# Filter spectra from sums over even and odd lags, with scalings and low parts of the first norm on GpSimd

## The diff under test

The lags are sorted into even and odd ones (rows of the filter network, of the decay and of the lag matrices). One matmul over the even lags and one over the odd lags, for 128 frequencies, replace two times two matmuls for 256; ScalarE copies the odd sum out of PSUM, and VectorE makes sum and difference of the two, which are the spectra of the 128 frequencies and of their mirrored ones. The transform matrices of the convolution take their frequencies in the same, mirrored order. The sums of absolute values are accumulated over the four parts in PSUM with 16 matmuls of 128 columns instead of 4 of 512, then turned by one transpose instead of four; the matmul that collected them into one row is gone, and the tap of the bias is made in four pieces. The bias rows are all loaded ahead. The spread of the norm is copied from PSUM to SBUF; GpSimd scales tiles 8 to 15 and makes the low parts of tiles 0 to 11. The shifts of tiles 0 to 7 go in pairs at ticks 14, 15, 16 and 18, and the high split of the first weight tile moves from tick 20 to 21.

```diff
+    parity = np.concatenate([np.arange(0, L, 2), np.arange(1, L, 2)])
+    mirrored = np.concatenate([theta[:, :P], theta[:, :P - 1:-1]], axis=1)
...
+    angle = (t * theta[:, :P])[parity]
+    lag = np.concatenate([np.cos(angle), np.sin(angle)], axis=1).reshape(2, P, 2 * P).transpose(1, 0, 2)
+    centred = pairs(np.cos(tau * mirrored), np.sin(tau * mirrored))
+    c["lag"] = np.ascontiguousarray(lag.reshape(P, 2 * 2 * P)).astype(f32)
...
-    b.hybias = put("hybias", "C", 10 * K, [1, 512])
-    b.lag = put("lag", "EX", 4 * K, [P, 2, 512])
+    b.hybias = put("hybias", "C", 10 * K, [P, 4, P])
+    b.lag = put("lag", "EX", 4 * K, [P, 2, 256])
...
-FILTER_TICK = (1, 6, 11, 16)
-STAGE_TICK = (0, 2, 3, 4)
+FILTER_TICKS = ((1, 3, 4, 5), (6, 8, 9, 10), (11, 13, 14, 15), (16, 18, 19, 20))
+AFTER_STORE = {1: [("low", 0), ("low", 1), ("low", 2), ("low", 3)],
+               2: [("low", 4), ("low", 5), ("scale", 8), ("scale", 9), ("low", 6), ("low", 7), ("scale", 10), ("scale", 11)],
+               3: [("scale", 12), ("scale", 13), ("scale", 14), ("scale", 15)] + [("low", k) for k in range(8, 12)]}
 SQUARE_TICK = 7
-SPLIT_HIGH = {20: 0, 26: 1}
+SPLIT_HIGH = {21: 0, 26: 1}
 SPLIT_LOW = {21: 0, 26: 1}
-SHIFT_TICK = {14: 0, 19: 1, 25: 2}
+SHIFT_TICK = {14: (0, 1), 15: (2, 3), 16: (4, 5), 18: (6, 7), 25: (8, 9, 10, 11)}
 PAIR_TICK = {24 + n: [(i, 2 * (n % 4)), (i, 2 * (n % 4) + 1)] for n in range(7) for i in (n // 4,)}
 PAIR_REST = [(1, 6), (1, 7)] + [(i, k) for k in range(8, 12) for i in range(2)]
-SCALE_TICK = {11: (0, 1), 12: (2, 3), 13: (4, 5), 15: (6, 7), 17: (8, 9), 18: (10, 11), 20: (12, 13), 21: (14, 15)}
+SCALE_TICK = {11: (0, 1), 12: (2, 3), 13: (4, 5), 15: (6, 7)}
...
-        def bias_row(f):
-            if f > 0:
-                pool.wait_ge(s.flt_sd, 3 * f)
-            pool.dma_start(b.hybias[:], g.hy_bias[:, f // 2, 512 * (f % 2):512 * (f % 2) + 512]).then_inc(s.flt_in, 16)
-
-        bias_row(0)
+        bias = g.hy_bias.rearrange("a o (c j n) -> j a (o c) n", c=2, j=4)
+        for j in range(4):
+            pool.dma_start(b.hybias[32 * j:32 * j + 1], bias[j]).then_inc(s.flt_in, 16)
         for q in range(4):
             pool.wait_ge(s.ada_pe_used, 2 + q)
             pool.dma_start(b.hT[:, 4 * q:4 * q + 4, :], g.hT[:, 4 * q:4 * q + 4, :]).then_inc(s.x_in, 16)
+        def low_part(k):
+
+            pool.wait_ge(s.norm_high, k + 1)
+            nc.gpsimd.tensor_tensor(b.xl[:, :, k, :], b.nu[:, k % 2, :].rearrange("p (v t) -> p v t", v=2),
+                                    b.xh[:, :, k, :].bitcast(F32), ALU.subtract).then_inc(s.norm_low, 1)
+
+        def scale(k):
+
+            pool.wait_ge(s.row_kept, rows_kept("spread", 0))
+            pool.wait_ge(s.norm_scaled, k)
+            nc.gpsimd.tensor_tensor(b.hT[:, k, :], b.hT[:, k, :], b.spread[:], ALU.mult).then_inc(s.norm_scaled, 1)
+
         for f in range(4):
             o, c = f // 2, f % 2
-            if f < 3:
-                bias_row(f + 1)
             pool.wait_ge(s.k_scaled, 4 * (f + 1))
             pool.dma_start(g.kf_d[o, c], b.kstage[:, f % 2]).then_inc(s.k_out, 16)
+            for kind, k in AFTER_STORE.get(f, ()):
+                if kind == "low":
+                    low_part(k)
+                else:
+                    scale(k)
         pool.wait_ge(s.k_out, 64)
...
                 for i in range(4):
-                    last = nc.tensor.matmul(ps[4][32 * i:32 * i + 32, :], b.ones[:, 0:32], b.flt_abs[:, i, :], start=True,
-                                            stop=True, skip_group_check=True)
+                    for j in range(4):
+                        last = nc.tensor.matmul(ps[4][32 * j:32 * j + 32, 0:P], b.ones[:, 0:32],
+                                                b.flt_abs[:, i, P * j:P * j + P], start=(i == 0), stop=(i == 3),
+                                                skip_group_check=True)
                 last.then_inc(s.flt_sum, 1)
             if stage == 2:
                 pe.wait_ge(s.row_kept, rows_kept("filter", f))
-                nc.tensor.matmul(ps[5][0:1, :], b.quads[:, 0:1], b.sabs[:], start=True, stop=True)
-                for i in range(4):
-                    last = nc.tensor.transpose(ps[4][:, P * i:P * i + P], b.sabs[:, P * i:P * i + P], b.ident)
-                last.then_inc(s.flt_sum, 1)
+                nc.tensor.transpose(ps[4][:, 0:P], b.sabs[:], b.ident).then_inc(s.flt_sum, 1)
                 pe.wait_ge(s.core_in, 32)
                 pe.wait_ge(s.flt_sd, 3 * f + 2)
-                for m in (1, 3):
-                    for h in range(2):
-                        last = nc.tensor.matmul(ps[2 + m // 2], b.lag[:, h, m * P:(m + 1) * P], b.flt_d[:, h, :],
-                                                start=(h == 0), stop=(h == 1))
-                    last.then_inc(s.k_mm, 1)
+                for odd in range(2):
+                    nc.tensor.matmul(ps[2 + odd], b.lag[:, odd, P:2 * P], b.flt_d[:, odd, :], start=True,
+                                     stop=True).then_inc(s.k_mm, 1)
...
             if stage == 3:
                 pe.wait_ge(s.flt_sd, 3 * f + 3)
-                for m in (0, 2):
-                    for h in range(2):
-                        last = nc.tensor.matmul(ps[4 + m // 2], b.lag[:, h, m * P:(m + 1) * P], b.flt_s[:, h, :],
-                                                start=(h == 0), stop=(h == 1))
-                    last.then_inc(s.k_mm, 1)
+                for odd in range(2):
+                    nc.tensor.matmul(ps[4 + odd], b.lag[:, odd, 0:P], b.flt_s[:, odd, :], start=True,
+                                     stop=True).then_inc(s.k_mm, 1)
...
-        def keep_spectra(f, parts):
-
-            for m in parts:
-                act.wait_ge(s.k_mm, 4 * f + (m // 2 + 1 if m % 2 else 2 + m // 2 + 1))
-                if f >= 2:
-                    act.wait_ge(s.k_out, 16 * f)
-                a.activation(b.kstage[:, f % 2, m, :], ps[2 + m // 2 if m % 2 else 4 + m // 2], ACT.Copy).then_inc(
-                    s.k_scaled, 1)
-
-        def shift(j):
-
-            act.wait_ge(s.ada_stored, 3 * (j + 1))
-            for k in range(4 * j, 4 * j + 4):
+        def keep_odd(f, cosine):
+
+            act.wait_ge(s.k_mm, 4 * f + 2 + 2 * cosine)
+            if f >= 2:
+                act.wait_ge(s.k_out, 16 * f)
+            a.activation(b.kstage[:, f % 2, 3 - cosine, :], ps[3 + 2 * cosine], ACT.Copy).then_inc(s.odd_lags, 1)
+
+        def shift(ks):
+
+            for k in ks:
+                act.wait_ge(s.ada_stored, 3 * (k // 4 + 1))
...
+            if tick == SQUARE_TICK + 4:
+                act.wait_ge(s.norm_spread, 1)
+                a.activation(b.spread[:], ps[0], ACT.Copy).then_inc(s.row_kept, 1)
+        shift(range(12, KT))
 
...
+                dve.wait_ge(s.row_kept, rows_kept("filter", f))
+                for j in range(4):
+                    last = v.tensor_tensor(b.tap[:, P * j:P * j + P], b.sabs[32 * j:32 * j + 1, :],
+                                           b.hybias[32 * j:32 * j + 1, f, :], ALU.mult)
+                chain(last)
                 dve.wait_ge(s.flt_sum, 2 * (f + 1))
-                dve.wait_ge(s.flt_in, 80 + 16 * (f + 1))
-                turned = ps[4].rearrange("p (i q w) -> p i q w", i=4, q=4)[:, :, :, 0]
-                chain(v.tensor_reduce(b.inv_sum[:, o, 4 * c:4 * c + 4], turned, AX.X, ALU.add))
-                chain(v.reciprocal(b.inv_sum[:, o, 4 * c:4 * c + 4], b.inv_sum[:, o, 4 * c:4 * c + 4]))
-                chain(v.tensor_tensor(b.tap[:], ps[5][0:1, :], b.hybias[:], ALU.mult))
+                chain(v.reciprocal(b.inv_sum[:, o, 4 * c:4 * c + 4],
+                                   ps[4][:, 0:P].rearrange("p (j w) -> p j w", j=4)[:, :, 0]))
                 dve.wait_ge(s.flt_sd, 3 * f + 2)
                 v.tensor_tensor(b.flt_s[0:1, 0, :], b.flt_s[0:1, 0, :], b.tap[:], ALU.add).then_inc(s.flt_sd, 1)
+
+        def join_lags(f, cosine):
+
+            even, odd = ps[2 + 2 * cosine], b.kstage[:, f % 2, 3 - cosine, :]
+            dve.wait_ge(s.odd_lags, 2 * f + cosine + 1)
+            v.tensor_tensor(b.kstage[:, f % 2, 1 - cosine, :], even, odd, ALU.add).then_inc(s.k_scaled, 1)
+            dve.wait_ge(s.k_scaled, 4 * f + 2 * cosine + 1)
+            parts = (even, odd) if cosine else (odd, even)
+            v.tensor_tensor(odd, *parts, ALU.subtract).then_inc(s.k_scaled, 1)
...
+        def split(ks):
+
+            for k in ks:
                 u = b.nu[:, k % 2, :].rearrange("p (v t) -> p v t", v=2)
                 dve.wait_ge(s.norm_shifted, 2 * (k + 1))
                 if k == 8:
                     dve.wait_ge(s.flt_mm, 16)
                     dve.wait_ge(s.flt_abs, 16)
                 v.tensor_copy(b.xh[:, :, k, :], u).then_inc(s.norm_high, 1)
+                if k < 12:
+                    continue
+                if k == 12:
+                    dve.wait_ge(s.norm_low, 12)
                 dve.wait_ge(s.norm_high, k + 1)
```

(74 more changed lines are left out.)

## The computation

```python
# modulation and norm of layer i
sh_l, sc_l, g_l = jnp.split((jax.nn.silu(c) @ ada_w[i] + ada_b[i])[:, None, :], 3, axis=-1)
u_lat = _rmsnorm(h_lat, norm_g[i]) * (1.0 + sc_l) + sh_l      # u_ctx likewise
q, k, v, hy, gate = _split(u_lat @ w_in, EVEN_SPLIT)

def _hyena_filters(L, w1, b1, f1, w2, b2, f2, w3):
    ...
    h = jnp.sin(f2.astype(F32) * (h @ w2.astype(F32) + b2.astype(F32)))
    h = (h @ w3.astype(F32)).reshape(L, HYENA_ORDER, 2, B_WIDTH)
    return h * jnp.exp(-t[:, None] * deltas[None, :])[:, None, None, :]

def _long_conv(u, h):
    k = jnp.concatenate([h[:, 0], jnp.zeros_like(h[:1, 0]), h[:0:-1, 1]], axis=0)
    k = k / jnp.sum(jnp.abs(k), axis=0, keepdims=True)
    uf = jnp.fft.rfft(u.astype(F32), n=2 * L, axis=1)
    kf = jnp.fft.rfft(k, n=2 * L, axis=0)
    ...
```

## Baseline

| what | before |
|---|---|
| time, median of 3 runs | 1430.98 us |
| the profiled execution, its time / its span | 1427.1 us / 1425.3 us |
| TensorE busy over the span | 1394.5 us (98%) |
| VectorE / ScalarE / GpSimd busy | 1040.4 / 568.5 / 366.5 us |
| granted TensorE clock, all 40 slices | 9 tenths or more |
| 80 to 100 us: TensorE / VectorE / ScalarE / GpSimd busy | 18.41 / 17.50 / 11.83 / 1.05 us |
| 100 to 120 us: the same | 18.03 / 13.59 / 11.44 / 0.53 us |
| GpSimd, one 128x512 f32 addition in SBUF (line 1354, mean of 32) | 1511 ns |
| VectorE, low part of a tile, 128x512 (line 863) | 0.69 us |

### One profiled run, no edit

One profiled execution on the slowest core, in us unless ns is written; L12 is line 12 of the kernel. 1 busy time (PEld: TensorE's weight loads), 2 busy tenths in 40 slices (PEclk: granted clock), 3 DMA queues, 4 the chain that ended last, 5 costly groups with the idle time before them and its releaser, 6 DMA issues.

```text
span 1425.3 us, 18359 instructions
## 1 busy us (share of the span) xinstructions
PE 1394.5 (98%) x7256; PEld 1131.4 (79%) x7256; DVE 1040.4 (73%) x1251; ACT 568.5 (40%) x828; POOL 366.5 (26%) x341
## 2 busy tenths in 40 slices
PE   5999999999999999999999999999999999999998
PEld 1335888888888788888888888889888878899987
DVE  4294999999999878789888845556645677677554
ACT  2554223222222333444333412214435666666432
POOL 1000543443443021112111333443100155432000
PEclk9999999999999999999999999999999999999999
DMA  9998547455555574446465866651424442333674
GB/s 345 412 371 345 185 148 236 158 183 164 191 174 157 158 234 147 160 126 199 156 215 180 320 232 215 221 195 64 163 89 152 145 148 91 117 103 106 219 257 144
DMA packets 62214, 271.73 MB, mean 191 GB/s; under 512 B 6624, under 2 KB 12720, under 8 KB 42288
## 3 DMA queue, kind: packets, MB, share of 16 engines
q1 hardware_dynamic: 41952, 192.93, 38.6%
q0 software_dynamic: 20176, 77.61, 17.1%
HBM read 256.62 MB, written 13.90 MB: 190 GB/s over the span
## 4 chain that ended last, share of the span: by engine, by line
PE 86%; DVE 6%; DMA 4%; ACT 2%; issue 2%; POOL 1%; ACTq 0%; DVEq 0%; POOLq 0%
PE banks L1212 17%; PE banks L1213 17%; PE banks L1216 17%; DMA ada_ring<-in_ada_first 2%; PE banks L2432 2%; PE banks L2433 2%; PE banks L2438 2%; PE banks L2182 2%; PE banks L2185 2%; PE banks L2179 2%; PE banks L1410 2%; PE banks L2457 2%; DVE wl L1160 1%; DMA hybias<-in_hy_bias 1%; PE banks L582 1%
## 5 line engine op out<-in xcount | busy, mean ns | idle before, releaser
L1212 PE MATMUL banks<-xh,wh 128*128 128x512 f32 (+1 forms) x1264 | 459.3, 372 | 0.0
L1213 PE MATMUL banks<-xl,wh 128*128 128x512 f32 (+1 forms) x1264 | 454.8, 368 | 0.0
L1160 DVE TENSOR_TENSOR wl<-raw,wh 128x2048 fp32r<-128x2048 f32 (+1 forms) x125 | 285.1, 2281 | 99.9 <-ACT wh L1154 99.8
L1154 ACT ACTIVATE wh<-raw 128x2048 fp32r<-128x2048 f32 (+1 forms) x125 | 236.7, 1894 | 229.0 <-PE banks L1216 126.4
L1212 PEld LDWEIGHTS banks<-xh,wh 128*128 128x128 f32 x1264 | 238.2, 188 | 45.0 <-issue 5.7
L1216 PE MATMUL banks<-xh,wl 128*128 128x512 f32 (+1 forms) x1264 | 272.1, 368 | 0.0
L1213 PEld LDWEIGHTS banks<-xl,wh 128*128 128x128 f32 x1264 | 238.3, 189 | 38.9 <-issue 0.2
L1216 PEld LDWEIGHTS banks<-xh,wl 128*128 128x128 f32 x1264 | 221.1, 189 | 39.3
L440 POOL DMA_DIRECT2D ada_w<-in_ada_rest x128 | 70.0, 547 | 473.7 <-DVE ada_acc L429 310.4
L417 DVE SCALAR_TENSOR_TENSOR ada_acc<-ada_w,cond,ada_acc 128x1024 f32<-128x1024 f32 x120 | 167.9, 1399 | 4.4 <-DMA ada_w<-in_ada_rest 2.2
L429 DVE SCALAR_TENSOR_TENSOR ada_acc<-ada_w,cond,ada_acc 128x1024 f32<-128x1024 f32 x90 | 131.5, 1461 | 0.0
(11 more groups left out here) (406 smaller groups left out, 2161.9 us busy)
## 6 DMA issues: line engine op xcount, KB each, us to landing
ada_w<-in_ada_rest POOLq DMA_DIRECT2D x128, 512.0 KB, 4.2
raw<-in_ev_tiles SPq DMA_DIRECT2D x52, 1024.0 KB, 6.5
ada_ring<-in_ada_first SPq DMA_DIRECT2D x32, 1024.0 KB, 12.9
raw<-in_out_tiles SPq DMA_DIRECT2D x16, 1024.0 KB, 5.9
raw<-in_od_wide SPq DMA_DIRECT2D x16, 1024.0 KB, 4.9
raw<-in_od_gates SPq DMA_DIRECT2D x16, 1024.0 KB, 4.9
raw<-in_out_wide SPq DMA_DIRECT2D x16, 1024.0 KB, 5.7
hT<-in_hT POOLq DMA_DIRECT2D x4, 1024.0 KB, 11.9
```

The lines of the kernel that those rows point to most:

```text
L1154: nc.scalar.activation(b.wh[:, t % 2, 0:width], b.raw[:, t % 2, 0:width], ACT.Copy).then_inc(s.hi_done, 1)
L1160: nc.vector.tensor_tensor(b.wl[:, t % 2, 0:width], b.raw[:, t % 2, 0:width], b.wh[:, t % 2, 0:width].bitcast(F32), ALU.subtract).then_inc( ...
L1212: nc.tensor.matmul(out, wh[:, k, :], b.xh[:, seg, k, :], start=(k == 0), stop=False)
L1213: nc.tensor.matmul(out, wh[:, k, :], b.xl[:, seg, k, :], start=False, stop=False)
```

## A guess before measuring

Transfers of the modulation matrix were taken as the bound. Holes of 5.3 us and 0.6 us of table, against joins about 1.3 us longer than a copy, were summed to 4 to 7 us less, say 6: 1425 us, range 1420 to 1430.

## Measured

The kernel needs nearly the same time, 0.17% more.

The changed kernel took 1431.64 us (median of 21 runs, 1429.93 to 1434.02), against 1429.54 us for the kernel before (21 runs, 1426.89 to 1432.22): a ratio of 1.0017, 95% interval 1.0011 to 1.0023. It is about 2.4 us slower. The forecast was 1425 us.

A forecast was written before the change was run, and what follows sets the result against it.

The forecast's parts named there:

- What bounds the stretch: Ahead of the first projection, transfers at 410 to 430 GB/s set the pace; TensorE limits only where a filter holds pieces back.
- the ring of five buffers: Buffers for modulation-matrix pieces; not refilled around 103.18 us, when three pieces went in a burst and transfers dropped to 224 and 299 GB/s.
- the 20 us of removed matmuls: TensorE work removed over four filters, some 5 us each: collecting matmul, half of two lag stages, three transposes; little can show.
- six holes in the transfers: Slices of 371, 332, 301, 380, 224 and 299 GB/s; against 420 they lack 5.3 us, which can be had.
- a smaller table: The smaller lag table, claimed to save about 0.6 us of transfer.
- The late holes: The slices of 380, 224 and 299 GB/s among the six holes, 3.1 us of the 5.3 us to be had.
- GpSimd's twenty operations: Work given to GpSimd, about 1.5 us each, 30 us in all, where it was nearly idle; most have several ticks of slack.
- The joins: On VectorE ahead of the next filter's first matmuls, about 1.3 us longer than a copy; counted against the gain.
- The strongest way to the other side: Last filter's spectra stored late behind GpSimd's eight operations (12 us), delaying tick 28: about 3 us later, 1434 us; slower had chance 0.06.

## Afterwards

### Why the prediction was wrong

- **What bounds the stretch: right.** The forecast said that the transfers of the modulation matrix set the pace, that TensorE's work counts only where it lets the ring of five buffers run dry, and that little of the 20 us of removed matmuls can show. TensorE's busy time fell by 9.9 us over the span and the kernel became 2.4 us slower.
- **The gain: right in kind, too large in size.** The forecast added up six holes in the transfers of the kernel before to 5.3 us, with 0.6 us for a smaller table. The three early holes (371 and 332 GB/s at 66 to 73 us, 301 GB/s at 88 us) did close: at 91 us the changed kernel had moved 2.4 us more of data. TensorE used the piece of tick 16 at 78.83 instead of 84.80 us, 6.0 us earlier, but most of that was slack of TensorE; at 84 us the transfers were 1.3 us ahead. The late holes, 3.1 us of the 5.3, were not had: they grew.
- **The step that failed: GpSimd's twenty operations were priced by their own length and their slack** ("about 1.5 us, 30 us in all, in a stretch where it was nearly idle"), **and the tap of the bias, cut into four instructions, was put at nothing.** GpSimd's operations took about 1.3 us each (medians 1.30 and 1.29), less than that. What was not priced is what they do to VectorE. A VectorE instruction with both inputs in SBUF waited here until GpSimd's running operation had ended, however short it was itself. The tap of each filter had become four such instructions, which multiply a copy of the filter's sums in SBUF by the bias: 5.29 us for the last filter, with GpSimd at work, against 1.15 us with that work given back to VectorE, and 1.17 us with GpSimd at work but the sums read from PSUM. The last filter's cosine matmuls waited 5.64 us for it, three pieces of the matrix stood behind them, and the transfers fell to 0 and 36 GB/s between 102 and 109 us.
- **That this is the main cause** is shown by one edit. With the tap's sums read from PSUM, and all of GpSimd's work, the joins and the matmuls kept, the kernel took 1426.18 us instead of 1431.64: 0.9980 [0.9971, 0.9988] of the time before instead of 1.0017. That is inside the range that was forecast (1420 to 1430 us), but it is 3.0 us of gain and not 6; the time lies near 1425 us in part because the forecast started from 1430.98 us, the median of three runs, where 21 runs of the kernel before gave 1429.54. The Trainium skill has the rule behind it, in SBUF — State Buffer, "Who interferes with whom": "A DVE instruction with two SBUF inputs contends with a GpSimd instruction that reads SBUF", and one with at most one such input, outside certain fast modes, does not. The traces agree on both: 1.01 us instead of 0.17 us for an addition of 8 columns with two inputs in SBUF, and 0.68 us, unchanged, for joins of 128x512 with one input in PSUM. Casts of 128x512 from SBUF to SBUF, with a single input, were held as well (1.27 and 1.50 us instead of 0.42 us); no run shows which mode they ran in.
- **The halves of the change were not additive.** With GpSimd's work given back to VectorE the kernel took 1427.14 us (0.9987); with only GpSimd's work put into the kernel before, whose tap read its sums from PSUM, 1430.14 us (1.0006); together 1431.64 us (1.0017).
- **The clock's share was not in the sum.** After the wait of 5.64 us TensorE ran at the lower of its two levels (1.2 GHz): the cosine matmuls took 3.78 us instead of 1.98, and the three pieces behind them 3.75 us instead of 2.78. Five unused matmuls put into the wait kept the clock at 1.00 and gave 1.5 us back by the medians (1430.12 us), 2.3 us by the ratios.
- **The joins were mis-sized, at what cost is open.** The joins (VectorE's sum and difference of the even and odd lags) were put at about 1.3 us more than a copy. Their instructions do take that (0.68 and 0.69 us), but they stand in VectorE's list behind scalings and casts, where the copies stood in ScalarE's: TensorE waited 2.73 us for one of them, and the step from tick 16 to 17 took 7.4 us instead of 3.5. Through it the transfers stayed at 409 to 426 GB/s, so no cost of it shows there. Moving work behind that join cut the wait to 0.75 us, but put ScalarE's shifts ahead of the last filter's absolute values, where TensorE then waited 9.90 us (1431.29 us in all). What this wait costs by itself is not measured.
- **The strongest way to the other side came about in part.** It was that the last filter's spectra, stored behind eight of GpSimd's operations, would be stored late and so hold up the split of the second weight tile and the products of tick 28, for 3 us. GpSimd finished those eight at 101.07 us and then waited 7.30 us for the joins; the store was late (issued at 108.37 us, before at 104.50) because the filter was. But the split was indeed late: ScalarE began it at 120.21 instead of 114.70 us, behind shifts that waited for four scalings and two low parts that GpSimd makes after that store, and the chain that ended last runs through them. With the tap read from PSUM the whole tail came 6.0 us earlier (114.21 us). So the effect was named rightly, and what set it off was the late tap and not the eight operations.

### What to carry to other kernels

Before work goes to GpSimd, look at what VectorE does at that time on the path that others wait for, and at where its inputs lie: an instruction with two inputs in SBUF can cost a whole GpSimd operation, and cutting one instruction into four multiplies that. Where one input can be read from PSUM instead of from its copy, the wait is gone; here that edit of three lines, which took another PSUM bank for the transpose, was worth 5.5 us. In a stretch that a ring of transfers feeds, add up what the transfers have moved, slice by slice: TensorE's lead of 6.0 us at one piece was 1.3 us of data, and the hole made by one wait took more than that away.

### What the runs showed of the hardware

- VectorE pieces of 1x128 with two inputs in SBUF took 1.25 to 1.41 us each beside GpSimd operations of 1.3 us that followed each other without a gap, and 0.28 us without them. Each ended 0.13 to 0.16 us after one of GpSimd's operations, so VectorE got in once for each of them.
- The waiting went the other way too. Beside a subtraction of 128x2048 on VectorE (3.87 us, 2.28 us in the kernel before) one of GpSimd's scalings took 3.14 us instead of 1.28. The subtraction began at 108.55 us, ahead of the first scaling at 108.98 us, and yet it was the first scaling that kept its usual length:

```profile
108.55 3.87 DVE L1194 TENSOR_TENSOR wl<-raw,wh 128x2048 fp32r<-128x2048 f32 x1 [0.48 <-ACT wh L1188]
108.98 1.28 POOL L572 TENSOR_TENSOR hT<-hT,spread 128x512 f32<-128x512 f32 x1
...
110.41 3.14 POOL L572 TENSOR_TENSOR hT<-hT,spread 128x512 f32<-128x512 f32 x1
```

- The mean granted clock was 0.75 between 40 and 60 us in the profiled execution of the kernel after, with TensorE busy for 15.39 of 20 us, and 1.00 in that of the kernel before, with 16.63 of 20 us. No cost of it shows: the transfers went on at 422 GB/s.
